# Expert blocks of a mixture-of-experts layer: a fixed 128 rows gathered and stored in place of a branch over four row counts

### What is the reference?

```python
    # order: the 2048 (token, expert) pairs sorted by expert; each expert has whole blocks of MOE_BLOCK = 128 slots
    x_pad = jnp.concatenate([xf, jnp.zeros((1, D), xf.dtype)], axis=0)
    xs = x_pad[slot_tok].reshape(n_blocks, MOE_BLOCK, D)

    def expert_block(args):
        e, xb = args
        h = jax.nn.silu(xb @ w_gate[e]) * (xb @ w_up[e])
        return h @ w_down[e]

    ys = lax.map(expert_block, (blk_eid, xs)).reshape(P, D)
    ys = ys * slot_w[:, None]
    out = jnp.zeros((N + 1, D), ys.dtype).at[slot_tok].add(ys)[:N]
```

### What does the change do?

The table's count is no longer read: every gather and every store moves 128 rows. Rows that a block has beyond its count belong to the blocks behind it, or to the cleared end of the list. The wait for the token numbers goes through the `gate` helper, a wait followed by an increment of a semaphore by the engine itself.

```diff
     def move_rows(eng, b, dma):
 
-        n = entry(eng, b, 3, P)
-        with eng.If(n < 65):
-            dma(64)
-        with eng.Else():
-            with eng.If(n < 81):
-                dma(80)
-            with eng.Else():
-                with eng.If(n < 97):
-                    dma(96)
-                with eng.Else():
-                    dma(P)
+        dma(P)
...
                 pool.dma_start(slot_token[:], io["tokens"][bass.ds(first, P), :]).then_inc(token_in, 16)
-                pool.wait_ge(token_in, 16 * b + 16)
+                gate(pool, token_in, 16 * b + 16, pool_passed)
                 move_rows(pool, b, lambda n: pool.indirect_dma_start(
                     x_sb[0:n, :], None, io["xn"],
                     bass.IndirectOffsetOnAxis(ap=slot_token[0:n, :], axis=0)).then_inc(x_in, 16))
```

### What does the profiler show before the change?

How to read it: one execution, slowest core, us unless ns; L and a number is a source line. 1 busy time by engine, 2 the same in 40 slices (tenths; PEclk the granted TensorE clock), 3 DMA queues, 4 the chain that set the end, 5 groups by cost and what they waited for, 6 DMA issues and landing times. The chain is left out here.

```text
span 2337.4 us, 27664 instructions
## 1 busy us (share of the span) xinstructions
PE 2078.0 (89%) x9588; PEld 1630.9 (70%) x9588; DVE 1119.7 (48%) x1222; ACT 876.1 (37%) x1022; POOL 153.6 (7%) x212
## 2 busy tenths in 40 slices
PE   3999999999989999999999897952999988998880
PEld 2888887888868777666666686842777766777660
DVE  4313232111135440256666443242888877887773
ACT  4111112222124333144444312112776666666660
POOL 0000000000000010000000000003111111011103
PEclk8999999999999999899999998966999999999995
DMA  5442322533216654132232243205999999999975
GB/s 120 52 46 41 40 41 35 85 84 77 72 55 149 157 136 107 42 82 71 71 84 56 91 144 120 73 18 189 316 349 337 349 321 318 336 336 332 320 272 220
DMA packets 190444, 358.98 MB, mean 154 GB/s; under 512 B 16161, under 2 KB 74530, under 8 KB 190386
## 3 DMA queue, kind: packets, MB, share of 16 engines
q1 hardware_dynamic: 171586, 296.17, 43.6%
q0 software_dynamic: 18800, 62.04, 8.5%
HBM read 310.19 MB, written 47.99 MB: 153 GB/s over the span
## 5 line engine op out<-in xcount | busy, mean ns | idle before, releaser
L1707 DVE TENSOR_TENSOR ex_wlo<-ex_raw,ex_whi 128x2048 fp32r<-128x2048 f32 x192 | 437.5, 2290 | 129.9 <-ACT ex_whi L1656 129.3
L1656 ACT ACTIVATE ex_whi<-ex_raw 128x2048 fp32r<-128x2048 f32 x192 | 365.6, 1915 | 197.8 <-DMA ex_raw<-in_w_exp_gate_dram 81.7
L323 PE MATMUL cm_o<-h_hi,cm_wlo 128*128 128x512 f32 x640 | 212.8, 414 | 4.2 <-DVE c_lo L493 4.2
L323 PE MATMUL cm_o<-h_lo,cm_whi 128*128 128x512 f32 x640 | 211.0, 411 | 0.0
L323 PE MATMUL cm_o<-h_hi,cm_whi 128*128 128x512 f32 x640 | 210.7, 410 | 0.0
L1054 PE MATMUL at_o<-at_pt,vx 128*128 128x512 f32 (+4 forms) x448 | 180.5, 484 | 0.0
L776 PE MATMUL qk_mm<-qk_wlo,h_hi 128*128 128x512 f32 (+1 forms) x416 | 167.3, 402 | 9.0 <-DVE qk_wlo L659 9.0
L313 DVE TENSOR_TENSOR cm_wlo<-cm_raw,cm_whi 128x1024 fp32r<-128x1024 f32 x48 | 58.7, 1222 | 238.4 <-ACT cm_whi L309 237.4
L889 ACT ACTIVATE at_pt<-at_st 128x512 f32<-128x512 f32 (+4 forms) x224 | 101.0, 451 | 190.7 <-PE at_st L1040 149.8
L777 PE MATMUL qk_mm<-qk_whi,h_lo 128*128 128x512 f32 (+1 forms) x416 | 165.3, 397 | 0.0
L778 PE MATMUL qk_mm<-qk_whi,h_hi 128*128 128x512 f32 (+1 forms) x416 | 164.1, 394 | 0.0
(11 more groups left out here) (290 smaller groups left out, 3774.9 us busy)
## 6 DMA issues: line engine op xcount, KB each, us to landing
ex_raw<-in_w_exp_gate_dram SPq DMA_DIRECT2D x64, 1024.0 KB, 7.1
ex_raw<-in_w_exp_up_dram SPq DMA_DIRECT2D x64, 1024.0 KB, 6.1
ex_raw<-in_w_exp_down_dram SPq DMA_DIRECT2D x64, 1024.0 KB, 6.6
cm_raw<-in_w_in_dram SPq DMA_DIRECT2D x40, 512.0 KB, 8.4
qk_raw<-in_w_in_dram SPq DMA_DIRECT2D x12, 1024.0 KB, 7.9
at_ka<-ka_scratch SPq DMA_DIRECT2D x32, 260.0 KB
qa_scratch<-qk_t POOLq DMA_DIRECT2D x8, 1024.0 KB, 13.2
at_qa<-qa_scratch SPq DMA_DIRECT2D x16, 512.0 KB
```

What stands on the lines that cost most here:

```text
L323: last = pe.matmul(out, w[s][:, k, :], y[:, k, c], start=(k == 0 and step == 0), stop=(k == KT - 1 and step == 2))
L1656: act.activation(w_hi[unit][:, s * HALF:(s + 1) * HALF], raw[2 * unit + s][:], ACT.Copy).then_inc(whi, 1)
L1707: dve.tensor_tensor(w_lo[unit][:, cols], raw[2 * unit + s][:], f32(w_hi[unit][:, cols]), ALU.subtract).then_inc(wlo, 1)
```

### How fast was the old version?

| | before |
|---|---|
| median of 3 runs | 2339.95 us (2335.05 to 2342.24) |
| profiled execution, own time | 2338.88 us |
| its span | 2337.4 us |
| TensorE / VectorE / ScalarE / GpSimd busy | 89% / 48% / 37% / 7% of the span |
| DMA packets | 190444, 358.98 MB, mean 154 GB/s |
| expert weight loads | 64 of each matrix, 1024 KB each: 32 blocks |
| gathers of x | 33 (1609.9 to 2250.4 us) |
| stores of y | 32 (1663.2 to 2286.9 us) |

### What was expected?

The prediction took DMA engines to bound the expert stage, TensorE close behind. Added bytes 33 us, last stores about 1 us, fill 2 us off: +32 us, so 2372 us, between 2350 and 2386; slower 0.88.

### What happened to the run time?

Change in run time: +1.6%.

The changed kernel takes 2377.14 us (median of 4, 2373.22 to 2379.24) beside 2339.63 us (median of 4): a ratio of 1.0161, 95% interval 1.0139 to 1.0182, so 37.5 us more. The profiled execution took 2373.22 us, the one before 2338.88, 34.3 us apart.

A forecast was written before the change was run, and what follows sets the result against it.

The forecast's parts named there:

- What bounds the stage: Expert stage: DMA engines set the pace, 93% filled at 315 GB/s from 1900 to 2000 us; TensorE close behind.
- The term of the sum: Expert stage: 128-row gathers and stores move 1.7 times the bytes, 1.3 us more per block, 42 us over 32 blocks.
- 30 blocks: Expert stage: first two or three blocks start with idle DMA engines, so about 1.1 us for 30 blocks, 33 us.
- small gaps: Expert stage, where TensorE is full: some of the 1.3 us per block hides there; about 1.1 us kept.
- The fill and the end: Fill: first gathers awaited, shorter GpSimd program, 2 us off. End: last two stores ahead of the combine, about 1 us more.
- The strongest case for the other side: Expert stage: at 355 GB/s a block takes 20.7 us, added bytes absorbed, 2339 or 2331 us; within 0.3% 0.08, faster 0.04.

The follow-up runs named there:

- The gather alone: Kernel before with only the gather of x always moving 128 rows, the store keeping its branches and counts: 2351.54 us, ratio 1.0057.
- the store alone: Kernel before with only the store of y always moving 128 rows, the gather keeping its branches and count: 2348.0 us, ratio 1.0051.

### Why was the prediction right?

It forecast 2372 us, 32 us more, from added bytes on DMA engines that already held the expert stage. Measured: 2377.14 us, 37.5 us more. The mechanism is right; that the loss per block came out as forecast is in part luck, as two of its terms were off in opposite directions.

**The main cause** is the 14.7 MB that the change adds (358.98 to 373.65 MB in the whole kernel). They share the 16 DMA engines with the weights, which TensorE waits for by way of ScalarE's and VectorE's splits. From 1700 to 2200 us the weights' queue brought 151.68 MB before and 144.51 MB after, so the same weights take 4.96% longer; 4.96% of a stage of 673.1 us (first turning of x to last store of y) is 33.4 us, and the stage grew by 34.0 us. That the bytes do this, and not the longer way of a block's own rows, two things show. As many added rows, stored from a constant tile to memory that nothing reads, with the block's own rows untouched, made the stage 33.4 us longer in the profiled execution, and by the medians of the whole kernel 19.8 us, or 28 with the 8.0 us by which that kernel's pause ahead of the combine is shorter. And TensorE waited for gathered rows only twice, while the stage filled, 46.1 us before and 45.1 after; later they lay ready some 6 us ahead. With the branches put back around 128 rows in all arms the kernel took 2374.9 us, 1.0162 times the kernel before: the GpSimd program is not the cause.

**What bounds the stage.** The prediction said DMA engines first, TensorE close behind. That held: ScalarE's waits for weights grew from 142.5 to 176.7 us in 500 us, and TensorE's busy time fell from 455.7 to 430.3 us, at a granted clock of 0.99 and 1.00.

**The term of the sum.** The prediction scaled all of queue 0's engine time, 1.9 us a block, by 1.7, and so added 1.3 us a block; it then kept 1.1 us for 30 blocks, since small gaps would hide some. The loss per block was as kept: 32 blocks passed from the first to the last turning of x in 651.4 us before and 687.3 after, 20.36 and 21.48 us a block, 1.12 us more. But it isn't made as the prediction had it. Queue 0 went from 9.1% of 500 us for 24 blocks, 1.9 us each, to 12.2% for 23 gathers, 2.65 us each: 0.75 us more, not 1.3. The rest is time in which the engines stood still: queues 0 and 1 together filled 96.8% before and 95.4% after. The two errors nearly cancel: the engine time was too high by half a microsecond per block, and gaps, which the prediction let absorb part of the loss, grew instead. It also let 30 blocks pay where all 32 did: 35.9 us from the first to the last turning of x. The stretch from there to the last store of y is 1.9 us shorter after the change (21.7 and 19.8 us), which leaves 34.0.

**The fill and the end.** The prediction took 2 us off because the first gathers are awaited and GpSimd has less to do before them; it put the load of the count and the branches at a few microseconds a block. Between the copy of y and its store they are worth 0.7 us (1.50 and 0.78 us). The first gather was issued 0.6 us earlier (1609.3 for 1609.9 us), the first turning of x began at 1613.8 us in both, and from there to the first copy of y it is 47.2 us before and 46.3 after. But it is 46.3 us also with the branches put back around 128 rows, so even these 0.9 us are not shown to come from the shorter program. It added 1 us for larger last stores ahead of the combine; the stretch from the last store to the first gather of y is 12.6 us before and 12.7 after, nothing lost.

**The strongest case for the other side** was that 97% busy engines could still give 355 GB/s, at which the larger block fits the old period. After the change the transfers from 1700 to 2200 us moved 337 GB/s, as against 334 before. The higher rate of one 50 us stretch (1650 to 1700 us) wasn't there for the taking; that stretch itself fell to 331. And the old period was 20.36 us, not the 20.8 that the prediction counted, so the 20.7 us of that case would have been a loss too, of 0.3 us a block.

**What stays open.** With 128 rows and 16.3 MB fewer bytes of gate weights the kernel got back about 20 of 37.5 us; waits moved from the gate to the up weights, and the runs don't say how the rest divides. The gather alone and the store alone cost 13 to 15 and 12 us, less than the whole together, but the executions with the store alone spread over 23 us (2339.3 to 2362.1). The stage's 33.4 us and the medians' 28 us for the same added bytes agree only within that kind of scatter. The added rows are more packets as well as more bytes (queue 0 moved 18800 packets before and 22384 after), and no run takes the two apart, nor the DMA engines from the memory behind them. Why the gaps between transfers grew is not shown either.

### What carries over to other kernels?

Where the transfers' share is 93 to 100% and an engine waits for them, rows moved for simplicity's sake cost time, even if nobody waits for those rows: here 110 rows of 4 KB a block cost 1.1 us of 20.4. Removing branches from an engine gives nothing when no other engine waits for what it issues: here the stores came 0.7 us sooner behind the copy of y, and the kernel's time did not move. An idle time labelled "issue" can be a wait for a landing. And when a test kernel's total disagrees with a theory about one stage, compare the stage's own marks too: here a pause behind the stage, 8.0 us shorter in the test kernel, hid part of the loss. One profiled execution is not enough to size it, as the scatter between executions of one kernel reached 23 us.

### What was not expected of the hardware?

Twice the rows can cost nearly the same engine time. The last store has the engines to itself. Here is the DMA view of it, before (64 rows, 4 us from 2288 us) and after (128 rows, 4 us from 2321 us):

```profile
DMA  9959759755950000000000000000000000000000
GB/s 328 246 123 369 164 123 369 164 123 123 328 164 0 0 0 0 0 0 0 0 0 0 0 0 0 0 0 0 0 0 0 0 0 0 0 0 0 0 0 0
...
q0 software_dynamic: 80, 0.26, 29.9%
```

```profile
DMA  0000000000996998999979600000000000000000
GB/s 0 0 0 0 0 0 0 0 0 0 532 410 287 492 492 328 369 369 532 410 328 451 246 0 0 0 0 0 0 0 0 0 0 0 0 0 0 0 0 0
...
q0 software_dynamic: 144, 0.52, 32.3%
```

In both windows of 4 us the store occupies 12 or 13 slices of 0.1 us. 0.26 MB from 64 partitions took 29.9% of the engines' time, 1.20 us; 0.52 MB from 128 partitions took 32.3%, 1.29 us, and each landed within 2.9 us of its issue. This fits the engine time of queue 0 in the full stage, 0.75 us more per block instead of 1.3. The Trainium skill, SBUF — State Buffer, section "Door 1: The DMA port swizzle (why `[64,N]` ≈ `[32,N]`)", says that partitions 0 to 63 reach only 8 of the 16 ports and that a transfer of them runs at little more than half the rate of one over 128. By that the trace agrees: 64 rows ran at half the rate of 128. Still the stage lost 34 us, so fewer microseconds of engine time per byte did not make the added bytes free.

The combine's first gather stands 12.6 and 12.7 us behind the last store in the kernels before and after, though that store lands within 2.9 us; with one extra store per block it stood 4.6 us behind, with two 7.5 us. The trace puts the wait down to TensorE's sequencer (PEq) at the line that opens the combine's part of the program, L1823 in the kernel before:

```profile
POOL cb_y L1835 <- PEq L1823: 12.1, 1, 12.1
```

With one extra store per block this wait is 4.1 us, with two 6.9. TensorE is not computing in it: its last product ended by 2284.8 us, and the gather was issued at 2299.6. What the sequencer does in that time, and why a longer GpSimd program shortens it, no run here isolates.
